# Four staging tiles for each projection output instead of two or three, and the second supertile's norm placed behind the first one's recurrence

## The chip, the cores and the metric

The kernel runs on all 8 cores of one Trainium2 chip. The batch has 8 sequences and each core takes one, with nothing exchanged between cores. The metric is the device time in microseconds of the slowest core. Differences below about 0.5% (some 5 us) are within what runs of this kernel differ by.

## What is computed

One decoder layer over a sequence of 4096 tokens with 1024 channels. Cut to what matters:

```python
hn = _rmsnorm(x, mix_norm_w)
aq, ak, av, ag, hq, hf, hi, hg = split(hn @ w_in, 8)         # eight blocks of 512 columns
attn = mixture of three dilated windows over rotary(aq), rotary(ak), av
f = lb + (1 - lb) * sigmoid(hf);  hkey = 1 - f;  hquery = silu(hq)
rec = chunked linear recurrence(hquery, hkey, hi, log f)      # 4 heads of 128
y_attn = _head_rmsnorm(attn, ...) * silu(ag)
y_hgrn = _head_rmsnorm(rec, ...) * silu(hg)
out = _rmsnorm(x + concat(y_attn, y_hgrn) @ w_out, final_norm_w)
```

## The kernel before

Three stages follow each other, written out by hand for each engine. The first (`*_p`, up to about 608 us on the core shown) makes all eight projections and the recurrence; the second (`*_b`) is the attention; the third (`*_c`) is the output projection with the last norm. The change lies in the first.

The first stage walks over 8 supertiles of 512 tokens. In each, TensorE makes 32 projections of 8 matmuls (`proj`, L437 and L435), in the order F and Q (four heads each, alternating), V, aq, ak, av, G, ag, four of each, into a ring of three PSUM banks `pp`. Between them it puts the small matmuls of the recurrence: the transpose of the decayed keys (`k_tr`, L455), the products inside a chunk (`intra`, L465 and L468), the state's update (`state_in`, L478), the outputs (`outputs`, L490 and L491) and the sum for the head norm (`norm_sum`, L499). Behind G 2, G 3, ag 0 and ag 1 it transposes the next supertile's normed input (`x_tr`, L446).

ScalarE moves most results out of PSUM, in program order. It copies the queries and keys into the tiles `qst` and `kst` (`queries_a` L623, `keys_a` L616), the values into `vst` (`values_a` L633) and writes the SiLU of the gate into `sgA` (`gate_a` L609). GpSimd writes the gated outputs of the recurrence to `yh` (`gated` L987). From these tiles SyncE's queue stores to scratch in HBM: the ring of `qst`, `kst`, `vst` and `yh` has two tiles each, that of `sgA` three. Before a tile is written again, the engine waits until the store from it has landed. SyncE's stores are in one fixed order too: queries, keys, then a wait for all of these stores, the two loads `RT` of the parts to be rotated, the values, then the recurrence's outputs, then the gates.

Between the copies, on the same ScalarE, stand the recurrence's functions: `decays` (L666, L669, L674), `keys_t` (L681, it frees the PSUM tile `ptr` for the next transpose), `square` (L688, which `norm_sum` waits for) and `norm` (L697, L699).

The next supertile's input norm is in three parts: VectorE sums the squares of its four tiles (`x_square`, L789), ScalarE makes the reciprocal root (`x_rstd`, L566 and L570), VectorE multiplies (`x_norm`, L798). For supertile 1 the squares stand behind the recurrence's last states of supertile 0 and ahead of `scale(0, 1)` (L895), which frees the PSUM tile that `outputs(0, 3)` needs. For the later supertiles they stand ahead of the supertile.

The weights (16 MB in float32) are loaded once, during supertile 0, by GpSimd's queue, which converts them; the x tiles of supertile 1 stand in that queue too, ahead of the weights G and ag.

Of the kernel before, what the change touches and what calls it, by code (L numbers as in the profile page):

```python
# [7 lines left out]
BF16 = mybir.dt.bfloat16  # L8
I32 = mybir.dt.int32
AF = mybir.ActivationFunctionType  # L10
ALU = mybir.AluOpType
# [51 lines left out]
def build(S=4096):  # L63
# [28 lines left out]
    with stack:  # L92
        def sem(name):
            return stack.enter_context(nc.semaphore(name))
# [53 lines left out]
        SQ = sb("SQ", [128, 512], BF16)  # L148
        LNR = [sb(f"LNR{i}", [128, 512], F32) for i in range(2)]
        Y1 = [sb(f"Y1_{h}", [128, 512], F32) for h in H4]  # L150
        yh = [sb(f"yh{i}", [128, 512], BF16) for i in range(2)]
        qst = [sb(f"qst{i}", [128, 512], BF16) for i in range(2)]
        kst = [sb(f"kst{i}", [128, 512], BF16) for i in range(2)]
        vst = [sb(f"vst{i}", [128, 4, 192], BF16) for i in range(2)]
        sgA = [sb(f"sgA{i}", [128, 512], BF16) for i in range(3)]
        RT1 = sb("RT1", [128, 512], BF16)
        RT2 = sb("RT2", [128, 512], BF16)
        CS = sb("CS", [128, 2, 512], F32)
# [120 lines left out]
        s_Rr = sem("Rr")  # L279
        s_Y1 = sem("Y1")  # L280
        s_yh = sem("yh")
        s_yho = [sem(f"yho{i}") for i in range(2)]
        s_qst = sem("qst")
        s_qo = [sem(f"qo{i}") for i in range(2)]
        s_kst = sem("kst")
        s_ko = [sem(f"ko{i}") for i in range(2)]
        s_vst = sem("vst")
        s_vo = [sem(f"vo{i}") for i in range(2)]
        s_sgA = sem("sgA")
        s_sgo = [sem(f"sgo{i}") for i in range(3)]  # L290
        s_RT = sem("RT")
        s_rab = sem("rab")
        s_RO = sem("RO")
# [58 lines left out]
        def sp_p(e):  # L352
            e.dma_start(out=CST[:], in_=cst_d[:, 0:32]).then_inc(s_cst, 16)
            e.dma_start(out=tp[6], in_=cst_d[:, C_IDENT:C_IDENT + 256]).then_inc(s_itr, 16)
            for j in H4:
                e.dma_start(out=xt[j][:], in_=x_v[0][:, j, :]).then_inc(s_xt[j], 16)
            e.dma_start(out=mnw[:], in_=mnw_d).then_inc(s_mnw, 16)
            e.dma_start(out=tpi, in_=pos_d).then_inc(s_pos, 16)
            e.dma_start(out=RST[:], in_=cst_d[:, C_RST:C_RST + 512]).then_inc(s_rst, 16)

            for k, t in enumerate((cosc, sinc)):
                e.wait_ge(s_sin, k + 1)
                e.dma_start(out=cs_d[k].rearrange("f (g i) -> g f i", g=16), in_=t).then_inc(s_cso, 16)

            def load_tables(st):
                if st:
                    e.wait_ge(s_RO, 2 * st)
                else:
                    e.wait_ge(s_cso, 32)
                for k, t in enumerate((COS, SIN)):  # L370
                    e.dma_start(out=t, in_=bass.AP(cs_t, k * 8 * S + st * 512, [[0, 16], [S, 8], [1, 512]])).then_inc(s_cs, 16)

            def rotated_out(st):
                tsl = slice(st * 512, (st + 1) * 512)
                for k, t in enumerate((RO1, RO2)):
                    e.wait_ge(s_RO, 2 * st + k + 1)
                    e.dma_start(out=rot_v[:, 8 * k:8 * k + 8, tsl], in_=t[:]).then_inc(s_roo, 16)

            for st in range(NST):
                tsl = slice(st * 512, (st + 1) * 512)  # L380
                if st:
                    rotated_out(st - 1)
                    load_tables(st)
                for c in H4:
                    e.wait_ge(s_qst, 4 * st + c + 1)
                    e.dma_start(out=qk_d[c][:, tsl], in_=qst[c % 2][:]).then_inc(s_qo[c % 2], 16)
                for c in H4:
                    e.wait_ge(s_kst, 4 * st + c + 1)
                    e.dma_start(out=qk_d[4 + c][:, tsl], in_=kst[c % 2][:]).then_inc(s_ko[c % 2], 16)
                for b in range(2):  # L390
                    e.wait_ge(s_qo[b], 32 * (st + 1))
                    e.wait_ge(s_ko[b], 32 * (st + 1))
                if st:
                    e.wait_ge(s_rab, 4 * st)
                for k, t in enumerate((RT1, RT2)):
                    e.dma_start(out=t[:], in_=rot_v[:, 8 * k:8 * k + 8, tsl]).then_inc(s_RT, 16)
                for j in H4:
                    n = 4 * st + j
                    e.wait_ge(s_vst, n + 1)
                    e.dma_start(out=v_d[n * 128:(n + 1) * 128, :], in_=vst[j % 2][:].rearrange("p c e -> p (c e)")).then_inc(s_vo[j % 2], 16)  # L400
                def recurrence_out(h):
                    e.wait_ge(s_yh, 4 * st + h + 1)
                    e.dma_start(out=yh_d[h][:, tsl], in_=yh[h % 2][:]).then_inc(s_yho[h % 2], 16)

                def gate_out(c):
                    e.wait_ge(s_sgA, 4 * st + c + 1)
                    e.dma_start(out=sg_d[c][:, tsl], in_=sgA[(4 * st + c) % 3][:]).then_inc(s_sgo[(4 * st + c) % 3], 16)
# [155 lines left out]
        def act_p(e):  # L563
# [40 lines left out]
            def gate_a(st, c):  # L604
                n = 4 * st + c
                t = proj_of(st, "ag", c)
                if n >= 3:
                    e.wait_ge(s_sgo[n % 3], 16 * (n // 3))
                e.activation(out=sgA[n % 3][:], in_=t, func=AF.Silu).then_inc(s_sgA, 1)  # L609

            def keys_a(st, c):
                n = 4 * st + c
                t = proj_of(st, "ak", c)
                if n >= 2:
                    e.wait_ge(s_ko[n % 2], 16 * (n // 2))
                e.activation(out=kst[n % 2][:], in_=t, func=AF.Copy).then_inc(s_kst, 1)  # L616

            def queries_a(st, c):
                n = 4 * st + c
                t = proj_of(st, "aq", c)  # L620
                if n >= 2:
# [13 lines left out]


            def first_keys_queries():
                for b in range(2):
                    e.wait_ge(s_qo[b], 16 * NST)
                    e.wait_ge(s_ko[b], 16 * NST)  # L640
# [71 lines left out]
            for st in range(NST):  # L712
# [63 lines left out]
        def dve_p(e):  # L776
# [138 lines left out]
            for st in range(NST):  # L915
# [24 lines left out]
                masked(st, 3)  # L940
                states(st, 3)
                if st == 0:
                    for j in H4:
                        x_square(st + 1, j)
                scale(st, 1)
                if more:
                    x_norm(st + 1, 0)
                    x_norm(st + 1, 1)
                scale(st, 2)
                scale(st, 3)  # L950
                if more:
                    x_norm(st + 1, 2)
                    x_norm(st + 1, 3)
# [3 lines left out]
        def pool_p(e):  # L957
# [23 lines left out]
            def gated(st, h):  # L981
                i = 4 * st + h
                e.wait_ge(s_Y1, i + 1)
                e.wait_ge(s_SG, i + 1)
                if i >= 2:
                    e.wait_ge(s_yho[i % 2], 16 * (i // 2))
                e.tensor_tensor(out=yh[i % 2][:], in0=Y1[h][:], in1=SG[:, h, :], op=ALU.mult).then_inc(s_yh, 1)  # L987

            def rotate(st):
                n = 4 * st  # L990
# [243 lines left out]
        def sp_b(e):  # L1234
# [10 lines left out]
            for b in range(3):  # L1245
                e.wait_ge(s_sgo[b], 16 * ((4 * NST + 2 - b) // 3))
            for b in range(2):
                e.wait_ge(s_yho[b], 32 * NST)
            for s in range(8):
                if s < 7:  # L1250
                    if s:
# [376 lines left out]
```

## Time and profile before

| | us |
|---|---|
| median of 3 runs | 1045.84 (1043.95 to 1048.16) |
| the profiled execution's own time | 1048.85 |
| its span on the slowest core (core 1) | 1047.3 |
| spans of cores 0 to 7 | 1041.1, 1047.3, 1046.4, 1041.8, 1039.7, 1034.3, 1044.7, 1039.5 |

Busy shares of the span on core 1: TensorE 86%, ScalarE 59%, VectorE 58%, GpSimd 40%. By 40 equal slices, TensorE is busy for 60 to 80% in the slices of supertile 0 and over 90% in those of supertiles 1 to 6. The page's lines 4 and 5 name who released whom; here the table of waits and the timelines by engine are read, since the change works at single waits. In a timeline a row gives the start in us, the duration in us, the engine, the line, the operation with output and inputs, the count and, in brackets, the idle time ahead of it with what ended it.

### The profile page before, as it was taken

How to read it: one execution, taken by the hardware profiler on the slowest of the kernel's cores; microseconds unless marked ns; L12 is line 12 of the kernel's file. 1: busy time of each engine (PE TensorE's matmuls, PEld its weight loads, DVE VectorE, ACT ScalarE, POOL GpSimd, SP SyncE). 2: the span in 40 equal slices, each digit the busy share in tenths (PEclk: the TensorE clock that was granted, in tenths of full speed). 3: DMA queues.
4: the chain of work that ended last, by engine and by line, in shares of the span. 5: the costliest groups of instructions: out<-in, count | busy, mean ns of one | idle time of the engine just before them, and what ended most of it. 6: DMA issues, size and time to landing. Idle time of an engine off the chain costs nothing.

```text
span 1047.3 us, 20351 instructions; the slowest of 8 cores (1034.3 to 1047.3 us)
## 1 busy us (share of the span) xinstructions
PE 898.4 (86%) x5792; PEld 474.5 (45%) x5792; DVE 610.3 (58%) x888; ACT 618.5 (59%) x992; POOL 418.7 (40%) x522
## 2 busy tenths in 40 slices
PE   1776989989999999999998978777689889699897
PEld 1333435445444454444543445544456555444333
DVE  5156365375464654664616447567468779656566
ACT  2344556456555674565654569677688988734443
POOL 5114244544445244452443646464453764600000
PEclk9998999999999999999998979787799999989999
DMA  9993521414124134142123464465585480169987
GB/s 172 162 196 85 129 59 66 152 36 141 62 72 131 46 95 118 51 152 46 66 72 101 137 169 122 118 167 130 148 190 147 107 206 17 45 234 316 292 294 280
DMA packets 126651, 139.56 MB, mean 133 GB/s; under 512 B 67152, under 2 KB 108752, under 8 KB 126032
## 3 DMA queue, kind: packets, MB, share of 16 engines
q1 hardware_dynamic: 107392, 111.65, 36.6%
q0 software_dynamic: 9024, 10.49, 6.6%
q10 hardware_dynamic: 10128, 16.12, 5.6%
q8 instruction: 52, 0.85, 0.3%
q14 instruction: 55, 0.45, 0.2%
HBM read 104.42 MB, written 42.21 MB: 140 GB/s over the span
## 4 chain that ended last, share of the span: by engine, by line
PE 46%; DMA 17%; issue 11%; ACT 10%; DVE 10%; POOL 2%; SPq 1%; ACTq 1%; DVEq 0%; POOLq 0%
PE pp L437 18%; PE pO L1308 6%; PE psc L1289 5%; PE pp L435 5%; DMA W_aq<-w_in 4%; PE pc L1516 3%; PE pc L1518 3%; ACT P L1336 3%; DMA yh_scr<-yh 2%; DMA yhl<-yh_scr 2%; DVE CUM L834 2%; DMA wso<-w_out 2%; DMA zt<-x 2%; POOL yh L987 2%; DVE acc L1394 2%
## 5 line engine op out<-in xcount | busy, mean ns | idle before, releaser
L1336 ACT ACTIVATE P<-psc 128x1024 bf16<-128x1024 f32 (+2 forms) x128 | 114.9, 953 | 24.0 <-PE psc L1289 23.8
L1289 PE MATMUL psc<-qTb,kTb 64*128 64x128 bf16 (+1 forms) x936 | 110.5, 364 | 13.0 <-ACT P L1336 8.1
L1462 POOL TENSOR_SCALAR_AFFINE_SELECT P<-P 128x512 bf16<-128x512 bf16 x128 | 88.5, 694 | 76.0 <-ACT P L1336 76.0
L1308 PE MATMUL pO<-P,V 128*128 128x128 bf16 (+1 forms) x752 | 103.6, 311 | 9.0 <-POOL P L1464 9.0
L979 POOL TENSOR_TENSOR qdec<-QS,E 128x512 bf16<-128x512 f32 x32 | 43.4, 1356 | 139.7 <-ACT E L669 105.4
L1308 PEld LDWEIGHTS pO<-P,V 128*128 128x128 bf16 x752 | 77.9, 129 | 34.7 <-issue 32.2
L826 DVE CAST Vt<-pp 128x512 bf16<-128x512 f32 x32 | 21.3, 684 | 118.8 <-PE pp L435 118.8
L971 POOL TENSOR_SCALAR stB<-stS,gt 128x128 bf16<-128x128 f32 x96 | 56.3, 602 | 84.6 <-DVE stS L888 84.4
L987 POOL TENSOR_TENSOR yh<-Y,SG 128x512 bf16<-128x512 f32 x32 | 47.3, 1491 | 93.3 <-ACT SG L602 67.2
L1516 PE MATMUL pc<-WO,yT 128*128 128x512 bf16 x256 | 67.7, 388 | 11.8 <-DMA yhl<-yh_scr 7.1
L1464 POOL TENSOR_SCALAR_AFFINE_SELECT P<-P 128x512 bf16<-128x512 bf16 x112 | 76.1, 680 | 0.0
L1289 PEld LDWEIGHTS psc<-qTb,kTb 64*128 64x128 bf16 x936 | 50.7, 124 | 54.1 <-issue 36.9
L1530 ACT ACTIVATE junkc<-zt 128x1024 bf16<-128x1024 f32 x32 | 33.8, 1057 | 66.0 <-DVE zt L1557 66.0
L437 PE MATMUL pp<-hnT,W_aq 128*128 128x512 bf16 x256 | 65.4, 407 | 6.7 <-DVE Vt L826 5.5
L1557 DVE TENSOR_TENSOR zt<-pc,zt 128x512 f32<-128x512 f32 x64 | 42.3, 687 | 46.1 <-PE pc L1518 23.4
L437 PE MATMUL pp<-hnT,W_F 128*128 128x512 bf16 x256 | 62.9, 390 | 7.1 <-ACT sgA L609 3.8
L1518 PE MATMUL pc<-WO,yhl 128*128 128x512 bf16 x256 | 67.5, 387 | 0.0
L437 PE MATMUL pp<-hnT,W_Q 128*128 128x512 bf16 x256 | 62.2, 387 | 3.4 <-DMA W_Q<-w_in 3.4
L1400 DVE TENSOR_TENSOR accF<-pO,acc 128x1024 f32<-128x1024 f32 x32 | 39.1, 1222 | 42.3 <-PE pO L1308 42.3
L789 DVE SCALAR_TENSOR_TENSOR hn<-xt 128x1024 bf16<-128x1024 f32 x32 | 48.2, 1505 | 26.2 <-PE ptr L446 16.2
L437 PE MATMUL pp<-hnT,W_ak 128*128 128x512 bf16 x256 | 62.3, 387 | 0.0
L1411 DVE SCALAR_TENSOR_TENSOR Y1b<-accF,CST,Rrb 64x512 f32<-64x512 f32 x64 | 60.4, 944 | 2.7 <-ACT Rrb L1357 1.7
(139 smaller groups left out, 1843.5 us busy)
## 6 DMA issues: line engine op xcount, KB each, us to landing
zt<-x SPq DMA_DIRECT2D x32, 512.0 KB, 8.3
out<-zt SPq DMA_DIRECT2D x32, 512.0 KB, 5.5
xt<-x ACTq DMA_DIRECT2D x24, 512.0 KB, 5.0
V<-v_scr SPq DMA_DIRECT2D x14, 768.0 KB, 8.9
v_scr<-vst SPq DMA_DIRECT2D x32, 192.0 KB, 2.0
qk_scr<-qst SPq DMA_DIRECT2D x32, 128.0 KB, 1.8
qk_scr<-kst SPq DMA_DIRECT2D x32, 128.0 KB, 1.8
yh_scr<-yh SPq DMA_DIRECT2D x32, 128.0 KB, 3.9
```

The lines of the kernel that those rows point to most:

```text
L435: ins = e.matmul(out=pp[b][:], lhsT=act[:, dc, u * 128:(u + 1) * 128], rhs=W[k][:, dc, :], start=(dc == 0), stop=(dc == 7))
L437: ins = e.matmul(out=pp[b][:], lhsT=W[k][:, dc, u * 128:(u + 1) * 128], rhs=act[:, dc, :], start=(dc == 0), stop=(dc == 7))
L971: e.tensor_scalar(out=stB[i % 2][:, c, :], in0=src, scalar1=gt[:, h, c:c + 1], scalar2=None, op0=ALU.mult).then_inc(s_stB, 1)
L987: e.tensor_tensor(out=yh[i % 2][:], in0=Y1[h][:], in1=SG[:, h, :], op=ALU.mult).then_inc(s_yh, 1)
L1289: ins = e.matmul(out=t[:, hh, col:col + w], lhsT=kTb[s % 2][hp, ks], rhs=qTb[s % 2][hp, qs], start=True, stop=True)
L1308: ins = e.matmul(out=pO[G % 2][:, hh, oc], lhsT=vb[:, hh * 64:hh * 64 + 128], rhs=prob(gp)[:, hh, col:col + w], start=g in opens and n_ == ...
L1336: e.activation(out=cols_of(prob(g)[:], g), in_=cols_of(psc[ring_of_unit[g] % 2][:], g), func=AF.Exp, scale=0.125).then_inc(s_exp, 1)
L1411: e.scalar_tensor_tensor(out=Y1b[hp, :], in0=accF[n % 2][hp, hh, :], scalar=CST[hp, C_AW + c:C_AW + c + 1], in1=Rrb[hp, :], op0=ALU.mult, ...
L1462: ins = e.affine_select(out=same, in_=same, pattern=[[0, 2], [0, 2], [1, 128]], compare_op=ALU.is_ge, fill=0.0, base=0, channel_multiplier=-1)
L1464: ins = e.affine_select(out=after, in_=after, pattern=[[0, 2], [0, nafter], [-1, 128]], compare_op=ALU.is_ge, fill=0.0, base=0, channel_mu ...
L1516: e.matmul(out=pc[i % 8][:], lhsT=yT[:, c, n * 128:(n + 1) * 128], rhs=WO[:, c, cols], start=(c == 0), stop=False)
L1518: ins = e.matmul(out=pc[i % 8][:], lhsT=yhl[st % 2][:, h, j * 128:(j + 1) * 128], rhs=WO[:, 4 + h, cols], start=False, stop=(h == 3))
```

## The change

The tiles `yh`, `qst`, `kst` and `sgA` are four each, one for each head or column block, with a semaphore each for their stores. An engine that writes one now waits for the store of the supertile before. `vst` stays at two. In supertile 0 the sums of squares of supertile 1 are split into two pairs around `scale(0, 1)`, `x_rstd(1)` moves behind `norm(0, 3)` and `x_norm(1, 0)`, `x_norm(1, 1)` move behind `scale(0, 3)`.

```diff
-        yh = [sb(f"yh{i}", [128, 512], BF16) for i in range(2)]
-        qst = [sb(f"qst{i}", [128, 512], BF16) for i in range(2)]
-        kst = [sb(f"kst{i}", [128, 512], BF16) for i in range(2)]
+        yh = [sb(f"yh{i}", [128, 512], BF16) for i in range(4)]
+        qst = [sb(f"qst{i}", [128, 512], BF16) for i in range(4)]
+        kst = [sb(f"kst{i}", [128, 512], BF16) for i in range(4)]
         vst = [sb(f"vst{i}", [128, 4, 192], BF16) for i in range(2)]
-        sgA = [sb(f"sgA{i}", [128, 512], BF16) for i in range(3)]
+        sgA = [sb(f"sgA{i}", [128, 512], BF16) for i in range(4)]
...
-                for b in range(2):
-                    e.wait_ge(s_qo[b], 32 * (st + 1))
-                    e.wait_ge(s_ko[b], 32 * (st + 1))
+                for c in H4:
+                    e.wait_ge(s_qo[c], 16 * (st + 1))
+                    e.wait_ge(s_ko[c], 16 * (st + 1))
...
             def queries_a(st, c):
                 n = 4 * st + c
                 t = proj_of(st, "aq", c)
-                if n >= 2:
-                    e.wait_ge(s_qo[n % 2], 16 * (n // 2))
-                e.activation(out=qst[n % 2][:], in_=t, func=AF.Copy).then_inc(s_qst, 1)
+                if st:
+                    e.wait_ge(s_qo[c], 16 * st)
+                e.activation(out=qst[c][:], in_=t, func=AF.Copy).then_inc(s_qst, 1)
...
                 norm(st, 1)
-                if more:
+                if more and st:
                     x_rstd(st + 1)
...
                 norm(st, 3)
+                if st == 0:
+                    x_rstd(st + 1)
...
                 if st == 0:
-                    for j in H4:
-                        x_square(st + 1, j)
+                    x_square(st + 1, 0)
+                    x_square(st + 1, 1)
                 scale(st, 1)
-                if more:
+                if st == 0:
+                    x_square(st + 1, 2)
+                    x_square(st + 1, 3)
+                elif more:
                     x_norm(st + 1, 0)
                     x_norm(st + 1, 1)
                 scale(st, 2)
                 scale(st, 3)
+                if st == 0:
+                    x_norm(st + 1, 0)
+                    x_norm(st + 1, 1)
                 if more:
                     x_norm(st + 1, 2)
                     x_norm(st + 1, 3)
```

Keys, gates and the recurrence's outputs are changed in the same way as the queries.

VectorE at the end of supertile 0, before: the last state, the squares of supertile 1 (`hn,ss<-xt`), the scaling of heads 1 to 3 (`Y_1` to `Y_3`) and the norms (`hn<-xt,rstd`).

```order
L888 SCALAR_TENSOR_TENSOR stC<-stS,gt,pkv 128x128
L789 SCALAR_TENSOR_TENSOR hn,ss<-xt 128x1024 x4
L895 SCALAR_TENSOR_TENSOR Y_1<-po,nHW,LNR 128x512
L798 SCALAR_TENSOR_TENSOR hn<-xt,rstd,mnw_sb 128x1024 x2
L895 SCALAR_TENSOR_TENSOR Y_2<-po,nHW,LNR 128x512
L895 SCALAR_TENSOR_TENSOR Y_3<-po,nHW,LNR 128x512
L798 SCALAR_TENSOR_TENSOR hn<-xt,rstd,mnw_sb 128x1024 x2
```

The same place after:

```order
L891 SCALAR_TENSOR_TENSOR stC<-stS,gt,pkv 128x128
L792 SCALAR_TENSOR_TENSOR hn,ss<-xt 128x1024 x2
L898 SCALAR_TENSOR_TENSOR Y_1<-po,nHW,LNR 128x512
L792 SCALAR_TENSOR_TENSOR hn,ss<-xt 128x1024 x2
L898 SCALAR_TENSOR_TENSOR Y_2<-po,nHW,LNR 128x512
L898 SCALAR_TENSOR_TENSOR Y_3<-po,nHW,LNR 128x512
L801 SCALAR_TENSOR_TENSOR hn<-xt,rstd,mnw_sb 128x1024 x4
```

Two of the squares moved behind `Y_1`, and two of the norms behind `Y_3`.

ScalarE from `norm(0, 1)` to `norm(0, 3)` in supertile 0, before: `lnr` and `rstd` are `x_rstd(1)`, `vst` the third and fourth copy of values, `SQ` the squares of heads 2 and 3.

```order
L697 ACTIVATE LNR<-pa,CST 128x512
L699 ACTIVATE LNR<-LNR 128x512
L566 ACTIVATE lnr<-ss,CST 128x4
L570 ACTIVATE rstd<-lnr 128x4
L633 ACTIVATE vst<-pp 128x4x2x64
L688 ACTIVATE SQ<-po 128x512
L633 ACTIVATE vst<-pp 128x4x2x64
L697 ACTIVATE LNR<-pa,CST 128x512
L699 ACTIVATE LNR<-LNR 128x512
L688 ACTIVATE SQ<-po 128x512
L697 ACTIVATE LNR<-pa,CST 128x512
L699 ACTIVATE LNR<-LNR 128x512
```

After:

```order
L698 ACTIVATE LNR<-pa,CST 128x512
L700 ACTIVATE LNR<-LNR 128x512
L633 ACTIVATE vst<-pp 128x4x2x64
L689 ACTIVATE SQ<-po 128x512
L633 ACTIVATE vst<-pp 128x4x2x64
L698 ACTIVATE LNR<-pa,CST 128x512
L700 ACTIVATE LNR<-LNR 128x512
L689 ACTIVATE SQ<-po 128x512
L698 ACTIVATE LNR<-pa,CST 128x512
L700 ACTIVATE LNR<-LNR 128x512
L566 ACTIVATE lnr<-ss,CST 128x4
L570 ACTIVATE rstd<-lnr 128x4
```

The pair `lnr`, `rstd` moved behind the last norm of the recurrence. TensorE's order is the same in both kernels.

## Rows read from the trace of the kernel before

**Rows 1.** Waits of TensorE, 57 to 125 us: total us, times, longest us.

```profile
PE pa L499 <- ACT SQ L688: 8.3, 2, 5.8
PE ptr L455 <- ACT kT L681: 5.8, 1, 5.8
```

**Rows 2.** Timeline of TensorE, supertile 0.

```profile
67.84 1.89 PE L437 MATMUL pp<-hnT,W_ak 128*128 128x512 bf16 x8
...
75.53 0.59 PE L455 MATMUL ptr<-identb,kinv 128*128 128x128 bf16 x4 [5.79 <-ACT kT L681]
...
101.91 0.59 PE L499 MATMUL pa<-SQ,onesb 128*128 128x512 bf16 x1 [5.79 <-ACT SQ L688]
...
103.21 3.20 PE L437 MATMUL pp<-hnT,W_G 128*128 128x512 bf16 x8
106.25 0.38 PE L499 MATMUL pa<-SQ,onesb 128*128 128x512 bf16 x1
...
109.92 0.61 PE L446 MATMUL ptr<-identb,hn 128*128 128x128 bf16 x8
```

**Rows 3.** Timeline of ScalarE, supertile 0; last row from supertile 3.

```profile
73.08 0.60 ACT L623 ACTIVATE qst<-pp 128x512 bf16<-128x512 f32 x1 [8.76 <-DMA qk_scr<-qst]
...
85.64 0.60 ACT L616 ACTIVATE kst<-pp 128x512 bf16<-128x512 f32 x1 [5.40 <-DMA qk_scr<-kst]
...
99.99 0.30 ACT L566 ACTIVATE lnr<-ss,CST 128x4 f32<-128x4 f32 x1 [6.16 <-DVE hn L789]
...
107.56 0.63 ACT L699 ACTIVATE LNR<-LNR 128x512 f32<-128x512 f32 x1
...
303.19 0.60 ACT L616 ACTIVATE kst<-pp 128x512 bf16<-128x512 f32 x1 [1.28 <-PE pp L437]
```

**Rows 4.** Timeline of VectorE, supertile 0.

```profile
94.44 1.23 DVE L789 SCALAR_TENSOR_TENSOR hn<-xt 128x1024 bf16<-128x1024 f32 x1
...
100.82 2.48 DVE L798 SCALAR_TENSOR_TENSOR hn<-xt,rstd,mnw_sb 128x1024 bf16<-128x1024 f32 x2 [0.26 <-ACT rstd L570]
```

**Rows 5.** Busy by stretch; the column behind POOL is the granted clock.

```profile
100.00:105.00 5.00, 3.09 (x14) 1.61 (x15) 3.79 (x4) 3.81 (x8) 0.00 (x0) 0.50 0.23 82
```

**Rows 6.** Timeline of TensorE, supertile 3, where no store is waited for.

```profile
293.92 1.89 PE L437 MATMUL pp<-hnT,W_ak 128*128 128x512 bf16 x8
...
312.83 0.38 PE L499 MATMUL pa<-SQ,onesb 128*128 128x512 bf16 x1 [0.65 <-ACT SQ L688]
...
315.50 0.38 PE L499 MATMUL pa<-SQ,onesb 128*128 128x512 bf16 x1
```

**Rows 7.** Stores issued at 61.5, 63.2, 79.3 and 92.1 us: size, us to landing.

```profile
qk_scr<-qst SPq DMA_DIRECT2D x1, 128.0 KB, 11.5
...
qk_scr<-qst SPq DMA_DIRECT2D x1, 128.0 KB, 11.4
...
qk_scr<-kst SPq DMA_DIRECT2D x1, 128.0 KB, 6.2
...
v_scr<-vst SPq DMA_DIRECT2D x1, 192.0 KB, 3.9
```

**Rows 8.** Timeline of SyncE's queue, supertile 0.

```profile
90.76 1.20 SPq L396 DMA_DIRECT2D RT<-qk_scr  x2
```

**Rows 9.** The last weights' issue (first and last start) and their landing.

```profile
L1014 POOL DMA_DIRECT2D W_ag<-w_in x2: 782/787/792, 25.3 to 26.0; - x2
...
DMA to landing us min/median/max: 50.0/57.0/64.0
```

**Rows 10.** The last x tile of supertile 1: issue, and us to landing.

```profile
23.18 0.63 POOL L1012 DMA_DIRECT2D xt<-x  x1 [0.20 <-issue]
...
xt<-x POOLq DMA_DIRECT2D x1, 512.0 KB, 55.2
```

**Rows 11.** Waits of TensorE, 125 to 612 us.

```profile
PE pp L437 <- ACT sgA L609: 3.8, 6, 1.1
PE pa L499 <- ACT SQ L688: 3.0, 7, 0.7
```

More of the change, by code:

```diff
@@ L281, in build @@
         s_yh = sem("yh")
-        s_yho = [sem(f"yho{i}") for i in range(2)]
+        s_yho = [sem(f"yho{i}") for i in range(4)]
         s_qst = sem("qst")
-        s_qo = [sem(f"qo{i}") for i in range(2)]
+        s_qo = [sem(f"qo{i}") for i in range(4)]
         s_kst = sem("kst")
-        s_ko = [sem(f"ko{i}") for i in range(2)]
+        s_ko = [sem(f"ko{i}") for i in range(4)]
         s_vst = sem("vst")
@@ L289, in build @@
         s_sgA = sem("sgA")
-        s_sgo = [sem(f"sgo{i}") for i in range(3)]
+        s_sgo = [sem(f"sgo{i}") for i in range(4)]
         s_RT = sem("RT")
@@ L385, in sp_p @@
                     e.wait_ge(s_qst, 4 * st + c + 1)
-                    e.dma_start(out=qk_d[c][:, tsl], in_=qst[c % 2][:]).then_inc(s_qo[c % 2], 16)
+                    e.dma_start(out=qk_d[c][:, tsl], in_=qst[c][:]).then_inc(s_qo[c], 16)
                 for c in H4:
                     e.wait_ge(s_kst, 4 * st + c + 1)
-                    e.dma_start(out=qk_d[4 + c][:, tsl], in_=kst[c % 2][:]).then_inc(s_ko[c % 2], 16)
-                for b in range(2):
-                    e.wait_ge(s_qo[b], 32 * (st + 1))
-                    e.wait_ge(s_ko[b], 32 * (st + 1))
+                    e.dma_start(out=qk_d[4 + c][:, tsl], in_=kst[c][:]).then_inc(s_ko[c], 16)
+                for c in H4:
+                    e.wait_ge(s_qo[c], 16 * (st + 1))
+                    e.wait_ge(s_ko[c], 16 * (st + 1))
                 if st:
@@ L402, in recurrence_out @@
                     e.wait_ge(s_yh, 4 * st + h + 1)
-                    e.dma_start(out=yh_d[h][:, tsl], in_=yh[h % 2][:]).then_inc(s_yho[h % 2], 16)
+                    e.dma_start(out=yh_d[h][:, tsl], in_=yh[h][:]).then_inc(s_yho[h], 16)
                 def gate_out(c):
                     e.wait_ge(s_sgA, 4 * st + c + 1)
-                    e.dma_start(out=sg_d[c][:, tsl], in_=sgA[(4 * st + c) % 3][:]).then_inc(s_sgo[(4 * st + c) % 3], 16)
+                    e.dma_start(out=sg_d[c][:, tsl], in_=sgA[c][:]).then_inc(s_sgo[c], 16)
                 if st == NST - 1:
@@ L606, in gate_a @@
                 t = proj_of(st, "ag", c)
-                if n >= 3:
-                    e.wait_ge(s_sgo[n % 3], 16 * (n // 3))
-                e.activation(out=sgA[n % 3][:], in_=t, func=AF.Silu).then_inc(s_sgA, 1)
+                if st:
+                    e.wait_ge(s_sgo[c], 16 * st)
+                e.activation(out=sgA[c][:], in_=t, func=AF.Silu).then_inc(s_sgA, 1)
             def keys_a(st, c):
@@ L613, in keys_a @@
                 t = proj_of(st, "ak", c)
-                if n >= 2:
-                    e.wait_ge(s_ko[n % 2], 16 * (n // 2))
-                e.activation(out=kst[n % 2][:], in_=t, func=AF.Copy).then_inc(s_kst, 1)
+                if st:
+                    e.wait_ge(s_ko[c], 16 * st)
+                e.activation(out=kst[c][:], in_=t, func=AF.Copy).then_inc(s_kst, 1)
             def queries_a(st, c):
@@ L620, in queries_a @@
                 t = proj_of(st, "aq", c)
-                if n >= 2:
-                    e.wait_ge(s_qo[n % 2], 16 * (n // 2))
-                e.activation(out=qst[n % 2][:], in_=t, func=AF.Copy).then_inc(s_qst, 1)
+                if st:
+                    e.wait_ge(s_qo[c], 16 * st)
+                e.activation(out=qst[c][:], in_=t, func=AF.Copy).then_inc(s_qst, 1)
             def values_a(st, j):
@@ L637, in first_keys_queries @@
             def first_keys_queries():
+                for c in H4:
+                    e.wait_ge(s_qo[c], 8 * NST)
+                    e.wait_ge(s_ko[c], 8 * NST)
                 for b in range(2):
-                    e.wait_ge(s_qo[b], 16 * NST)
-                    e.wait_ge(s_ko[b], 16 * NST)
                     e.wait_ge(s_vo[b], 16 * NST)
@@ L984, in gated @@
                 e.wait_ge(s_SG, i + 1)
-                if i >= 2:
-                    e.wait_ge(s_yho[i % 2], 16 * (i // 2))
-                e.tensor_tensor(out=yh[i % 2][:], in0=Y1[h][:], in1=SG[:, h, :], op=ALU.mult).then_inc(s_yh, 1)
+                if st:
+                    e.wait_ge(s_yho[h], 16 * st)
+                e.tensor_tensor(out=yh[h][:], in0=Y1[h][:], in1=SG[:, h, :], op=ALU.mult).then_inc(s_yh, 1)
             def rotate(st):
@@ L1243, in gates @@
                 e.dma_start(out=sgl[n % 2][:], in_=sg_d[c][:, t0:t0 + 512]).then_inc(s_sgl[n % 2], 16)
[L1245 to L1248, printed above, removed]
+            for c in H4:
+                e.wait_ge(s_sgo[c], 16 * NST)
+                e.wait_ge(s_yho[c], 16 * NST)
             for s in range(8):
```

## The prediction

> **What bounds the kernel now.** I read the table of waits of TensorE first, since it is busy for most of the span, and read it by supertile, because a mean over the stage hides where it waits. In supertile 0, between 57 and 125 us, it waits 5.8 us once for `keys_t` (the transposed keys' tile) and 8.3 us in two waits for `square` [rows 1]. In supertiles 1 to 7 none of the waits on ScalarE's stores is long: six waits for the gate's copy are 3.8 us together [rows 11]. So what the change can give back lies mostly in supertile 0.
>
> Then I followed each of the three back, on ScalarE's timeline. The first: ScalarE stands 8.76 us at the third copy of queries, until the store of the first has landed, and `decays` and `keys_t` are queued behind it; TensorE stops at 69.7 and goes on at 75.53 [rows 2, 3]. The second: it stands 5.40 us at the third copy of keys, with `square(0, 0)` behind it [rows 3]; this gives the shorter of the two `square` waits, 8.3 − 5.8 = 2.5 us [rows 1]. The third is no store: ScalarE stands 6.16 us at `x_rstd(1)` until VectorE has summed four tiles of squares (first one at 94.44), with the values' copy and `square(0, 2)` behind it; TensorE waits 5.79 us, until 101.91 [rows 2 to 4]. All three are on TensorE's own path, and TensorE's order never leaves it time to make up.
>
> A second view gives the whole loss. From the first projection of ak to the last head's norm sum supertile 0 takes 106.25 − 67.84 = 38.4 us [rows 2]; the same instructions take 315.50 − 293.92 = 21.6 us in supertile 3 [rows 6]. The difference is 16.8 us. The three waits are 14.1 us of it [rows 1]. The rest, 2.7 us, is mostly the clock: after the wait of 5.79 us that ends at 101.91 the norm sum takes 0.59 us where it takes 0.38 at 106.25, and the eight matmuls of G 0 take 3.20 us where those of ak 0 take 1.89 [rows 2]; the granted clock of that stretch is 0.50, which is 1.2 GHz [rows 5].
>
> **The change, part by part.** All times are of core 1, the slowest in the profiled execution; its own time is 1048.85 us, 3.0 above the median of the runs, 1045.84. I take what is gained off the median.
>
> *Queries and keys in four tiles, the norm of supertile 1 moved: −16.8 us gross.* With no wait for a store and no wait for the squares, the stretch runs at supertile 3's pace. TensorE's and ScalarE's instructions are the same ones, so nothing is added to their work. The weights are no limit: the last lands at 26.0 + 64.0 = 90.0 us [rows 9], and ag, which needs it, comes at about 96 by this pace.
>
> *What is late next: the values' copy, +4.6 us.* The values keep two tiles, and their stores stand in SyncE's queue behind a wait for all stores of queries and keys and behind the two loads `RT`. Before, this was hidden: the third copy of values stood behind the wait for the squares. Now it is early. The fourth copy of keys ends at 303.19 + 0.60 − 293.92 = 9.9 us after ak 0 [rows 3, 6], so at 77.7, and its store goes out then, while weights still stream. A store of the same size issued at 79.3 took 6.2 us to land [rows 7], so 84.0. The two loads take SyncE 1.20 us [rows 8], so the first values' store goes out at 85.3. One issued just after the weights' end took 3.9 us [rows 7]; that would be 89.2, and as it goes out while weights are still moving I take their end, 90.0. TensorE would reach `norm_sum(0, 2)` at 67.84 + 312.83 − 293.92 = 86.75 [rows 6]; it gets it when the third values' copy and `square(0, 2)` are done, some 1.4 us after the tile is free (before, `norm_sum` follows the end of `x_rstd` by that much [rows 2, 3]), so at 91.4. That is 4.6 us late. The bounds: none, if the stores are fast (all landing in 2 us less each), and 10 us, if each takes the 11.5 us of the first store [rows 7] in place of 6.2.
>
> *The clock after that wait, +0.8 us.* The waits of 5.79 us were followed by the half clock, the one of 2.5 us was not; 4.6 lies between, so half of the some 1.7 us that G 0 and its neighbours lost [rows 2]; bounds 0 and 1.7.
>
> *Squares in two pairs, on VectorE: nothing.* The x tiles land at 23.8 + 55.2 = 79.0 [rows 10], and the squares would start at about 94.44 − 9.4 = 85 [rows 4]. `scale(0, 1)` stands behind two squares of 1.4 us each and itself takes under 1 us, so the tile for `outputs(0, 3)` is free at about 88.7, under cover of the values' wait until 91.4. Without that cover it would cost about 1.9 us against 86.75. The third and fourth square end by 91.5, under the same cover.
>
> *`x_rstd(1)` behind the last norm, +0.7 us.* Before, TensorE goes from the last norm sum (106.25) to the first transpose of supertile 1 (109.92) in 3.7 us without waiting [rows 2]. Now that transpose needs the last `norm` (it ends 1.9 us after the sum's start, at 107.56 + 0.63 [rows 3]), `x_rstd` (0.6 us) and one product of 1.24 us [rows 4], with the hops 4.3 us. Bounds: 0.3 (hops overlap) and 2 (the table load of the gates, which `x_rstd` now delays, reaches the next transposes).
>
> *Gates in four tiles: −3.8 us.* The fourth gate's copy no longer waits for a store, and TensorE's second F of the next supertile gets its bank [rows 11]. All six waits go; nothing else is due in that place. Bounds: −1.9, if half reappears at the next wait for keys or values, and −4.5 with what stands behind.
>
> *Outputs of the recurrence in four tiles: nothing.* GpSimd waits less, but what follows it (the rotation) is needed by nobody for tens of us; its stores go out sooner, which is part of the gates' gain.
>
> *Sum:* −16.8 + 4.6 + 0.8 + 0.7 − 3.8 = −14.5 us. The stages behind work relative to the start of the attention and shift with it. 1045.84 − 14.5 = 1031.3; I say 1031.5.
>
> **The rivals.** *The values' wait does not come.* If the stores of queries, spread out earlier, leave the keys' last store to land in about 2 us, only the 1.9 us of `scale(0, 1)` remain: −16.8 + 1.9 + 0.7 − 3.8 = −18.0, or 1028. For it speaks that the load on the queue falls off after 75 us; against it the 6.2 us of a store issued at 79.3 [rows 7].
>
> *The stores stack up.* Eight stores now go out within 17 us, while the weights stream. If each is served behind the one ahead of it, the last of the keys lands with the end of the weights at 90 and the values' store at about 91.3 + 3.9 = 95.2 [rows 7 to 9]; the wait is then 5.2 us longer and the half clock certain (+0.9): −14.5 + 6.1 = −8.4, or 1037.5. Against it: the two first stores, issued 1.7 us apart, took 11.5 and 11.4 us and so landed 1.6 us apart [rows 7]; their delays overlapped. The Trainium skill, "DMA: Bandwidth & Descriptors", section "Queues, rings and completion order", says that each DMA engine goes round the queues that have work, a packet of descriptors at a time; by it every further store would wait for its own turn behind a packet of weights. By that rule the time is this rival's 1037.5, by the rows the forecast's.
>
> *The gain is given back.* The attention stage's start is earlier but something there, or another core, sets the end. The cores' spans differ by 13 us, and any one may be the slowest in a run; but each has the same program and the same weight stream. About −2 us, or 1044.
>
> *Slower.* The x tiles of supertile 1 share the weights' queue, and VectorE takes its instructions in order. If the stores that now go out earlier held that queue up, two squares would stand waiting with `scale(0, 1)` behind them, and with it `outputs(0, 3)` and TensorE. It starts to cost when the tiles land after about 88.6 (91.4 less two squares), 9.6 us later than now [rows 10]. To end 5.2 us slower than before, the tiles must land 14.5 + 5.2 = 19.7 us later still, at 108: then 1051. Against it: the stores ahead of that point hold 1 MB, as before, and only their time changes.
>
> **How the numbers follow.** The forecast has 0.60, the values' wait missing 0.16, the stores stacked 0.14, the gain given back 0.06, slower 0.04. The forecast's own bounds (values 0 to 10, in likely parts 2 to 8, clock 0 to 1.7, the gates ±1.5, the slowest core another one, which has longer gate waits) make 1027 to 1036. The range takes in the second and third case and goes from 1025 to 1038.5. What a measurement of this kernel can tell from no change is about 0.5%, 5.2 us, so between 1040.6 and 1051.1. Faster: 0.60 + 0.16 + 0.14 and a little of the rest, 0.92. Same: 0.05. Slower: 0.03.
>
> **What would show it.** In the profile after, ScalarE's idle rows at `qst` and `kst` in supertile 0 are gone; the one at `lnr` (L566) is under 1 us; in their place stands one at the third `vst`, released by the store of the first, some 4 to 5 us, and TensorE waits about as long at a norm sum near 91. TensorE has no 5.8 us wait for `kT`. The first F of supertile 1 starts some 11 us earlier than now. From 125 us on no wait for `sgA` stands in TensorE's table. The stretch from the attention's start to the end is as long as before, within 3 us. The prediction is wrong if the values' wait is under 2 or over 8 us, if the clock falls at another place, or if the last part of the kernel becomes longer.

## The result, and the profile after

The changed kernel takes 1033.39 us (median), against 1047.0 for the kernel before in the same session; the ratio is 0.9871, with a 95% interval of 0.9838 to 0.9903. In a later session it was 0.9898 (0.9844 to 0.9953). So the change makes the kernel 1.0 to 1.3% faster, 10.7 to 13.5 us. I had forecast 1031.5, 14.3 us faster. (Now and then an execution on either kernel is some per cent longer, with one die at a lower clock; ratios here leave those out on both sides, medians do not.)

The profiled execution took 1032.89 us; core 3 is the slowest with a span of 1031.4. The waits of TensorE in supertile 0 on that core, as total us, times and longest us, answer to [rows 1]:

```profile
PE pa L499 <- ACT SQ L689: 6.1, 1, 6.1
PE ptr L455 <- DVE kinv L860: 1.6, 1, 1.6
PE ptr L446 <- DVE hn L801: 0.4, 1, 0.4
```

The wait for `kT` is gone, two waits for `SQ` have become one, and that one is as long as the longest before (6.1 against 5.8 us). TensorE's timeline shows where (answers to [rows 2]):

```profile
66.44 1.89 PE L437 MATMUL pp<-hnT,W_ak 128*128 128x512 bf16 x8
...
90.81 0.58 PE L499 MATMUL pa<-SQ,onesb 128*128 128x512 bf16 x1 [6.11 <-ACT SQ L689]
...
92.10 2.98 PE L437 MATMUL pp<-hnT,W_G 128*128 128x512 bf16 x8
94.92 0.38 PE L499 MATMUL pa<-SQ,onesb 128*128 128x512 bf16 x1
...
99.16 0.61 PE L446 MATMUL ptr<-identb,hn 128*128 128x128 bf16 x8 [0.41 <-DVE hn L801]
```

It is the third norm sum again, as before, but by ScalarE's timeline the cause is another one (answers to [rows 3]):

```profile
89.47 0.60 ACT L633 ACTIVATE vst<-pp 128x512 bf16<-128x512 f32 x1 [7.06 <-DMA v_scr<-vst]
89.96 0.59 ACT L689 ACTIVATE SQ<-po 128x512 bf16<-128x512 f32 x1
...
96.76 0.28 ACT L566 ACTIVATE lnr<-ss,CST 128x4 f32<-128x4 f32 x1
```

No copy of queries or keys has idle time for a store, and `lnr` has none for the squares. Instead ScalarE stands 7.06 us at the third copy of values, until the store of the first has landed. SyncE's queue tells why that store is late (start us, us from the first issue to the last, count):

```profile
70.30 6.34 SPq L389 DMA_DIRECT2D qk_scr<-kst  x4
81.60 1.20 SPq L396 DMA_DIRECT2D RT<-qk_scr  x2
82.90 8.86 SPq L400 DMA_DIRECT2D v_scr<-vst  x4
```

The last keys' store goes out at 76.3, the rotary loads wait until it has landed at 81.5, and the first values' store stands behind them until 82.9.

TensorE's table from 115 to 600 us has no wait for the gate's copy in front of a projection (answers to [rows 11]; 3.8 us on core 1 before, 5.9 as a mean over the cores between supertile 0 and the attention):

```profile
PE ptr L455 <- DVE kinv L860: 10.9, 6, 1.8
PE ptr L455 <- ACT kT L682: 4.8, 1, 4.8
PE pp L437 <- DVE Vt L829: 4.1, 7, 1.2
PE pa L499 <- ACT SQ L689: 3.3, 6, 1.4
```

The slowest core is another one in each execution, and the cores' spans spread by 13 us, so the gain is told apart by stretch, with means over the eight cores of a profiled execution. The stretches are cut at the first matmul of ak in supertile 0, the first F of supertile 1 and the first scores of the attention.

| mean over cores, us | to ak 0 | ak 0 to F of supertile 1 | supertiles 1 to 7 | attention to end | span |
|---|---|---|---|---|---|
| before | 66.5 | 50.6 | 486.9 | 437.8 | 1041.8 |
| after | 65.9 | 42.9 | 481.9 | 435.0 | 1025.7 |

The second column is the change's work in supertile 0, −7.7 us; the third the gates', −5.0 us. The first and the last column hold nothing that was changed. In the executions of the other kernels below the last lies between 433.8 and 437.5 whatever was edited, so most of its 2.8 us here can be the spread of executions. That leaves 12.7 us for the two columns in the middle, between the two measured gains of 13.5 and 10.7.

### The profile page after: what moved, and what is told of

Same layout as the page of the kernel before. It is cut to its first block, busy times and chain, and to the rows that moved or that the text cites. A ratio compares the mean times of both kernels' runs of the same rounds, so it can differ in the third digit from the quotient of the medians.

```text
span 1031.4 us, 20383 instructions; the slowest of 8 cores (1018.4 to 1031.4 us)
## 1 busy us (share of the span) xinstructions
PE 894.1 (87%) x5792; PEld 472.8 (46%) x5792; DVE 614.2 (60%) x888; ACT 619.8 (60%) x992; POOL 426.6 (41%) x522
## 4 chain that ended last, share of the span: by engine, by line
PE 54%; DMA 12%; DVE 11%; issue 10%; ACT 9%; SPq 1%; ACTq 1%; DVEq 0%; POOL 0%; POOLq 0%
PE pp L437 28%; PE pO L1316 7%; PE psc L1297 6%; DMA zt<-x 5%; PE pp L435 4%; ACT P L1344 4%; DVE CUM L837 2%; DMA W_Q<-w_in 2%; DMA v_scr<-vst 2%; DMA wso<-w_out 1%; DVE zt L1556 1%; PE ptr L446 1%; DVE Y1b L1419 1%; DVE acc L1402 1%; PE pc L1524 1%
## 5 line engine op out<-in xcount | busy, mean ns | idle before, releaser
L996 POOL TENSOR_TENSOR yh<-Y,SG 128x512 bf16<-128x512 f32 x32 | 50.3, 1599 | 68.1 <-ACT SG L602 68.1
L437 PE MATMUL pp<-hnT,W_aq 128*128 128x512 bf16 x256 | 68.4, 422 | 4.4 <-DVE Vt L829 4.4
L1419 DVE SCALAR_TENSOR_TENSOR Y1b<-accF,CST,Rrb 64x512 f32<-64x512 f32 x64 | 61.5, 960 | 2.7 <-ACT Rrb L1365 1.7
```

Source lines behind the costliest of these rows:

```text
L437: ins = e.matmul(out=pp[b][:], lhsT=W[k][:, dc, u * 128:(u + 1) * 128], rhs=act[:, dc, :], start=(dc == 0), stop=(dc == 7))
L996: e.tensor_tensor(out=yh[h][:], in0=Y1[h][:], in1=SG[:, h, :], op=ALU.mult).then_inc(s_yh, 1)
L1419: e.scalar_tensor_tensor(out=Y1b[hp, :], in0=accF[n % 2][hp, hh, :], scalar=CST[hp, C_AW + c:C_AW + c + 1], in1=Rrb[hp, :], op0=ALU.mult, ...
```

## The experiments

The two halves of the change (tiles and norm) were tried each alone, then the new wait was attacked in two ways. The table has the same stretches, mean over cores, with TensorE's wait at norm sums in supertile 0, for the gates, and ScalarE's for the values' stores in supertile 0. The ratio is to the kernel before, on the same chip.

| us | ak 0 to F | supertiles 1 to 7 | wait SQ | wait sgA | ScalarE at vst | ratio |
|---|---|---|---|---|---|---|
| before | 50.6 | 486.9 | 8.4 | 5.9 | 0.0 | 1 |
| norm moved only | 44.9 | 486.2 | 4.5 | 5.3 | 2.6 | 0.9959 |
| tiles only | 43.0 | 482.2 | 6.0 | 0.0 | 0.2 | 0.9897 |
| after (both) | 42.9 | 481.9 | 5.7 | 0.0 | 6.8 | 0.9871 |
| gates and outputs only | 49.8 | 481.3 | 8.7 | 0.0 | 0.0 | 0.9976 |
| after, two output tiles | 42.8 | 481.0 | 5.5 | 0.0 | 6.5 | not known |
| after, values' stores first | 37.5 | 481.1 | 1.6 | 0.0 | 3.1 | 0.9857 |
| four values' tiles, norm moved | 37.1 | 482.3 | 0.0 | 0.0 | 0.0 | 0.9864 |
| four values' tiles, norm not moved | 42.3 | 481.8 | 5.8 | 0.0 | 0.0 | 0.9908 |
| both attacks, norm moved | 37.6 | 478.8 | 0.0 | 0.0 | 0.0 | 0.9885 |
| the same, scaling first | 36.6 | 482.6 | 0.2 | 0.0 | 0.0 | 0.9877 |

The ratios go by the slowest core and are uncertain by some 3 to 6 us either way, so most rows' ratios are not told apart from each other. The first stretch is steadier and is what tells theories apart: its mean was 42.9 us in both executions of the changed kernel, and the cores of the first one lie between 42.2 and 43.4 us. In the kernel before they are wider apart, from 48.3 to 52.5.

**The norm moved alone.** The kernel before with the edit of `x_rstd`, the squares and `x_norm`.

```diff
-                if more:
+                if more and st:
                     x_rstd(st + 1)
...
                 norm(st, 3)
+                if st == 0:
+                    x_rstd(st + 1)
```

> The kernel before with the norm of supertile 1 moved, and all tiles as before. Theory (each late thing is hidden by the next): the waits for the stores of queries and keys stay, the 5.8 us wait at the third norm sum goes, and in its place comes a shorter one for the values' store, some 2 us, as the stores now go out at the end of the weights' stream. Gain 3 to 5 us against before. Rival (the norm move is worth its whole 5.8 us and 1.7 us of half clock by itself): gain 7 us. Rival (the move is worth nothing, all comes from the tiles): 0.

Ratio 0.9959 (0.9924 to 0.9995): 4 us, but the interval goes from under 1 to 8 us and does not shut out the rival's 7. The stretch is 5.7 us shorter, between the theory's 3 to 5 and the rival's 7. Part of that is not the edit's: TensorE's wait for `kT`, which stands ahead of everything that was moved, is 1.5 us here in the mean over the cores and 3.0 before (1.6 with the gates alone changed, below). What the rows do show is the theory's mechanism. ScalarE has no idle time at `lnr`, but stands at the store of keys and then, shorter, at the store of values:

```profile
78.24 0.60 ACT L616 ACTIVATE kst<-pp 128x512 bf16<-128x512 f32 x1 [5.59 <-DMA qk_scr<-kst]
89.50 0.60 ACT L633 ACTIVATE vst<-pp 128x512 bf16<-128x512 f32 x1 [1.37 <-DMA v_scr<-vst]
```

These rows are of core 4, the slowest; over the cores the values' wait is 2.6 us in the mean and 4.5 on core 6. That it is shorter than in the changed kernel because the waits ahead of it have moved the copy to 89.5 us, near the end of the weights' stream, is argued and not tried.

**The tiles alone.** The changed kernel with the norm's three parts in their old places (the reverse of the diff above, and of the one on VectorE).

> The changed kernel with the norm of supertile 1 in its old place, four tiles each as changed. Theory: the waits for queries and keys go (8.3 us and some 1.3 us of half clock), those for the gates go (3.8 us), the 5.8 us wait behind the squares stays and hides the values' store: TensorE waits 6 to 8 us at the third norm sum, some by each cause. As the values' store asks for nearly the same 6 us as the squares, the kernel is only 0 to 2 us slower than the changed one. Rival (the parts add up): 5 to 7 us slower than the changed one.

Ratio 0.9897 (0.9865 to 0.9929), and the stretch is 43.0 us against 42.9 with the norm moved as well. So in the stretch the norm's move adds nothing to the tiles, and the rival (the parts add up, 5 to 7 us) falls. (The ratios differ by 2.7 us, within their intervals.) Both causes stand behind each other in this trace, on ScalarE of core 2:

```profile
86.48 0.30 ACT L566 ACTIVATE lnr<-ss,CST 128x4 f32<-128x4 f32 x1 [6.17 <-DVE hn L790]
87.67 0.60 ACT L633 ACTIVATE vst<-pp 128x512 bf16<-128x512 f32 x1 [0.55 <-DMA v_scr<-vst]
```

The 6.17 us for the squares cover all but 0.55 us of the wait for the values' store.

**The gates and outputs alone.** The kernel before with four `sgA` and four `yh`.

```diff
-                if n >= 3:
-                    e.wait_ge(s_sgo[n % 3], 16 * (n // 3))
+                if st:
+                    e.wait_ge(s_sgo[c], 16 * st)
```

> The kernel before with four tiles for the gates and for the recurrence's outputs, all else as before. Theory: TensorE's waits for the gate's copy (5.9 us mean over the cores) go, supertile 0 up to the first F of supertile 1 stays at 50.6 us (mean), and the stretch from there to the attention is 5 us shorter. Gain 4 to 6 us. Rival (the time comes back as a longer wait for the values' store, whose wait in supertiles 1 to 7 is 4.0 us on ScalarE): gain under 2 us.

The waits for `sgA` are gone and supertiles 1 to 7 take 481.3 us in place of 486.9, which is 5.6 us shorter and so the whole of what the changed kernel gains in that column (5.0). The output tiles were changed along with the gates' here; the next run takes them away again. The ratio is 0.9976 (0.9948 to 1.0003), or 2.5 us, less than the 4 to 6 expected and not told from nothing by its interval. The stretch is shown; how much of it reaches the slowest core is not.

**Two output tiles again.** The changed kernel with `yh` back at two, a control for the kernels below, which need the room.

```diff
-                if st:
-                    e.wait_ge(s_yho[h], 16 * st)
-                e.tensor_tensor(out=yh[h][:], in0=Y1[h][:], in1=SG[:, h, :], op=ALU.mult).then_inc(s_yh, 1)
+                if i >= 2:
+                    e.wait_ge(s_yho[i % 2], 16 * (i // 2))
+                e.tensor_tensor(out=yh[i % 2][:], in0=Y1[h][:], in1=SG[:, h, :], op=ALU.mult).then_inc(s_yh, 1)
```

> The changed kernel with two tiles again for the recurrence's outputs. Theory: GpSimd waits for their stores again, some 20 us in sum over the stage, and nobody waits for GpSimd: TensorE's table has no wait for sgA and the stretches are those of the changed kernel within 1 us (mean over the cores). Rival (the gates' stores, queued behind the outputs', are late again): TensorE waits 2 us or more for sgA.

GpSimd's table has its waits back (to 600 us):

```profile
POOL yh L996 <- DMA yh_scr<-yh: 23.2, 14, 3.5
```

and both stretches are those of the changed kernel within 1 us, with no wait for `sgA`. The third and fourth output tile are worth nothing in these stretches; 23.2 us of waiting on GpSimd cost TensorE nothing. The one execution that could be compared, 1032.09 us, gives no ratio.

**Four tiles for the values.** The changed kernel with four `vst` and two `yh`.

```diff
-        vst = [sb(f"vst{i}", [128, 4, 192], BF16) for i in range(2)]
+        vst = [sb(f"vst{i}", [128, 4, 192], BF16) for i in range(4)]
...
-                if n >= 2:
-                    e.wait_ge(s_vo[n % 2], 16 * (n // 2))
+                if st:
+                    e.wait_ge(s_vo[j], 16 * st)
```

> The changed kernel with four tiles for the values as well, and two again for the recurrence's outputs, which makes the room. Theory (the new wait of 6.1 us at the third norm sum is for a values' tile whose store has not landed): ScalarE's idle row at the third values' copy is gone, TensorE waits at most 2 us there (for the scaling of head 1 behind two squares), no half clock follows, and the kernel is 5 to 7 us faster than the changed one. Rival (the squares on VectorE would hold TensorE as long): TensorE still waits 5 us, same time. Rival (two tiles of outputs bring the gates' waits back): 3 us of the gain is lost again and stands as waits for sgA.

Ratio 0.9864 (0.9816 to 0.9912), and in a second session, beside the changed kernel, with this expectation:

> Four tiles for the values, two for the outputs, norm moved, once more beside the changed kernel. Theory (5.7 us of wait and some 0.7 us of half clock on every core, so on the slowest too): 4 to 7 us faster than the changed kernel. Rival (the slowest core is set by what comes behind, the cores' spans spread by 15 us in any run): under 2 us.

0.9847 (0.9776 to 0.9917) there, the changed kernel 0.9898. In both executions profiled the stretch is 37.1 us, 5.8 us shorter than after, and on every core it is 37.1 to 37.3. TensorE's waits in supertile 0:

```profile
PE po L490 <- DVE Y L898: 1.8, 1, 1.8
PE ptr L455 <- DVE kinv L860: 1.6, 1, 1.6
PE ptr L446 <- DVE hn L801: 0.4, 1, 0.4
```

So the wait of 6 us was for a values' tile, and the 1.8 us under it is the scaling of head 1 behind two squares, which the prediction had priced at 1.9 "without that cover". The ratios do not confirm the size: 0.9864 against the changed kernel's 0.9871 in the first sessions is under 1 us, not the 5 to 7 expected, and 0.9847 against 0.9898 in the second is 5 us (the medians of the executions that the ratios use are 1029.0 and 1033.9), with overlapping intervals both times. The 5.8 us of the stretch are shown, their worth on the slowest core is not settled. The gates' waits did not come back.

**The changed kernel again**, as the measure for these.

> The changed kernel itself, unaltered, on the chip of the next two. Its ratio to the kernel before is within the interval measured first, 0.984 to 0.990.

0.9898 (0.9844 to 0.9953); the stretch is 42.9 us, the same to 0.1 us.

**The values' stores first in the queue.** The changed kernel, with `vst` at two, and this block moved ahead of the wait for all stores of queries and keys.

```diff
+                for j in H4:
+                    n = 4 * st + j
+                    e.wait_ge(s_vst, n + 1)
+                    e.dma_start(out=v_d[n * 128:(n + 1) * 128, :], ...)
                 for c in H4:
                     e.wait_ge(s_qo[c], 16 * (st + 1))
                     e.wait_ge(s_ko[c], 16 * (st + 1))
```

> The changed kernel with the values' four stores ahead of the wait for all stores of queries and keys and of the two rotary loads in SyncE's queue, in every supertile. The values keep two tiles. Theory (the store is late because it is queued behind that wait): the first values' store goes out at its copy, some 3.5 us earlier, and lands 3 to 5 us earlier, so ScalarE waits 2 to 4 us in place of 7; the small waits for it in later supertiles go as well (2 to 4 us on ScalarE in sum, under 1 us on TensorE). 3 to 4 us faster than the changed kernel. Rival (the weights' stream alone makes it land at 89 whatever its issue): same time as the changed kernel.

Ratio 0.9857 (0.9813 to 0.99), which is not told apart from the changed kernel's 0.9871. The stretch is 37.5 us, 5.4 us shorter than after, more than the 3 to 4 expected. The queue and ScalarE on core 6:

```profile
79.29 8.11 SPq L393 DMA_DIRECT2D v_scr<-vst  x4
87.87 1.58 SPq L400 DMA_DIRECT2D RT<-qk_scr  x2
```

```profile
84.82 0.60 ACT L633 ACTIVATE vst<-pp 128x512 bf16<-128x512 f32 x1 [2.60 <-DMA v_scr<-vst]
```

With the first keys' store at nearly the same moment (70.1 us here, 70.3 there), the values' store goes out 3.6 us earlier than in the changed kernel (82.9) and has landed 4.7 us earlier (ScalarE goes on at 84.8 against 89.5), while weights are still landing. Of the 4.7 us, 1.1 are a shorter way: 5.5 us from issue to landing, where it took 6.5 behind the two rotary loads. So its lateness was its place in SyncE's queue, and the rival that the weights alone hold it until 89 falls. No byte and no tile was added for this.

**Four values' tiles with the norm not moved.**

> Four tiles for values, queries, keys and gates, two for the outputs, and the norm of supertile 1 in its old place. Theory (the norm's move is worth nothing while the values' store is late and its whole price once it is not): the stretch from ak 0 to the first F of supertile 1 takes 43 us against 37.1 with the norm moved, TensorE waits 5.8 us at the third norm sum behind the squares, and the kernel is 5 to 7 us slower than the one with the norm moved. Rival (the move is worth nothing in any case, as VectorE has time): 37 us, same time.

The stretch is 42.3 us against 37.1 with the norm moved, 5.2 us; ScalarE's row:

```profile
87.79 0.30 ACT L566 ACTIVATE lnr<-ss,CST 128x4 f32<-128x4 f32 x1 [6.16 <-DVE hn L790]
```

Ratio 0.9908 (0.9878 to 0.9938), 4.6 us above the 0.9864 with the norm moved, a little under the 5 to 7 expected and with overlapping intervals. In the stretch the same edit of the norm that is worth 0.1 us with two values' tiles is worth 5.2 us with four.

**Both attacks, and the scaling first.** First both edits together:

> Four tiles for the values, two for the outputs, norm moved, and the values' stores ahead of the rotary loads in SyncE's queue. Theory: both edits take away the same wait, so together they give what four values' tiles give alone, 37 us for the stretch and 1.0 us at most behind it. Same time as with the four tiles alone, within 2 us. Rival (the rotary loads, now later, hold something up: the rotation, or the last supertile's queries): slower by 2 us or more.

On seven cores the stretch is 37.1 us, as with four values' tiles alone: both take away the same wait, and nothing is gained by both. The mean is 37.6 because core 1 needs 41.3. There TensorE waits 1.8 us for the scaling of head 1 and, 0.6 us after it has gone on, 1.8 us for the weights of G; the half clock follows, and G 0 takes 3.44 us in place of 1.89. Ratio 0.9885 (0.983 to 0.994). Then `scale(0, 1)` moved ahead of all squares:

```diff
                 if st == 0:
+                    scale(st, 1)
                     x_square(st + 1, 0)
                     x_square(st + 1, 1)
-                scale(st, 1)
+                else:
+                    scale(st, 1)
```

> As the kernel with both edits (four tiles for values, two for outputs, the values' stores first in SyncE's queue), and the scaling of head 1 ahead of all four squares of supertile 1 on VectorE. Theory: the 1.8 us that TensorE still waits for that scaling goes, and nothing else becomes late; the stretch from ak 0 to the first F of supertile 1 takes 35.5 to 36 us in place of 37.6. Rival (the squares, now later, hold up the reciprocal root and the first transpose of supertile 1): TensorE waits 2 us more there, 37.5 us or more.

On five cores the stretch is 35.8 us, as expected, and the 1.8 us are gone. On the other three (2, 4 and 7) it is 37.4, 37.4 and 38.8. On core 7 TensorE's timeline shows what is late there:

```profile
85.66 1.89 PE L437 MATMUL pp<-hnT,W_G 128*128 128x512 bf16 x8 [3.44 <-DMA W_G<-w_in]
```

The weights for G have not landed. (Cores 2 and 4 wait 2.1 us for them.) On that core TensorE reaches them at 82.2, which is before they are there, so this place is then bound by the weights' stream. Ratio 0.9877 (0.9829 to 0.9926), no better than without this edit. The version I would keep is the one with four values' tiles (0.9864 and 0.9847 in two sessions, against 0.9871 and 0.9898 for the changed kernel) or, nearly as short in its stretch, the one with the values' stores first (0.9857); the intervals of the slowest core do not separate the two.

## Why the prediction was right, and where its sizes were off

*The loss in supertile 0 is three waits on ScalarE's stores and squares, and the half clock after the long ones.* Right. In the profile after, ScalarE's waits for stores of queries and keys (12.3 us mean over the cores before) are 0, and TensorE's wait for `kT` (3.0 us mean, 5.8 on the core predicted) is gone.

*The values' copy is late next.* Right in mechanism and moment: foreseen is the third norm sum at 91.4 us, after it stands at 90.81. Two terms behind it were off and met by chance. The keys' last store took 5.2 us where 6.2 was taken, and the values' store went out at 82.9, not 85.3; but it took 6.5 us, where 3.9 was taken from a store issued after the weights' end. I had then put in the weights' end, 90.0. The store landed close to it, at 89.4, but the run with the values' stores first shows that the weights' end is not what holds it.

The size was too small. Counted from ak 0, the third norm sum stands at 90.81 − 66.44 = 24.4 us, against 312.83 − 293.92 = 18.9 in supertile 3 [rows 6]; that is 5.5 us late, where 4.6 was forecast. The wait itself is 6.1 us (5.7 in the mean over the cores), as supertile 3 has a wait of 0.65 us in that place which the prediction's reference took in. And ScalarE's idle row is 7.06 us, not 4 to 5: it stands from 82.4, TensorE only from 84.7.

*The half clock after it, 0.8 us.* Too low, and by a wrong step. The granted clock of 88 to 91 us on core 3 is 0.50, and from 91 to 95 it is 0.59 (the columns behind POOL are clock, DMA share and GB/s):

```profile
88.00:91.00 3.00, 0.19 (x1) 0.10 (x1) 0.87 (x2) 1.31 (x3) 0.00 (x0) 0.50 0.14 38
91.00:95.00 4.00, 4.00 (x18) 2.01 (x18) 0.75 (x1) 2.18 (x4) 0.00 (x0) 0.59 0.29 99
```

From that norm sum to the next it takes 94.92 − 90.81 = 4.11 us, against 2.67 in supertile 3 [rows 6]: 1.4 us. The prediction had taken half of 1.7 us, because 4.6 lay between a wait with the half clock behind it and one without. But a wait of that length cost no less. Core 5 of the same execution waited 4.27 us:

```profile
89.77 0.59 PE L499 MATMUL pa<-SQ,onesb 128*128 128x512 bf16 x1 [4.27 <-ACT SQ L689]
...
94.48 0.63 PE L499 MATMUL pa<-SQ,onesb 128*128 128x512 bf16 x1
```

From one norm sum to the next that is 4.71 us, 2.0 more than in supertile 3; core 2 waited 4.79 us and needs 4.71 as well.

*The squares in pairs cost nothing under cover, 1.9 us without.* Right; with the cover taken away TensorE waited 1.8 us.

*`x_rstd` behind the last norm, 0.7 us.* From the last norm sum to the first transpose of supertile 1 TensorE takes 99.16 − 94.92 = 4.24 us, against 3.67 before [rows 2]: 0.6 us, of which 0.41 are a wait. Nearly right.

*The gates, −3.8 us.* All the waits went, as forecast. The size was too small: I had read the wait on the slowest core alone, the mean was 5.9 us, and supertiles 1 to 7 are 5.0 us shorter.

*The stores stack up* and *the values' wait does not come.* Both did not happen. In the changed kernel the eight stores of queries and keys on core 3 took 9.3, 8.0, 8.0, 7.8, 6.4, 6.7, 6.0 and 5.2 us to land, each less or little more than the one before. The turn by turn service that the Trainium skill describes ("DMA: Bandwidth & Descriptors", "Queues, rings and completion order") does not show here as a whole turn for each further store of a queue. While these stores went out, what the DMA engines moved fell from 222 GB/s (70 to 75 us, core 3) to 141 (75 to 80); that this is why the later ones were quicker is not shown, and the first two values' stores, at 133 GB/s, again took 6.5 and 7.2 us.

*The sum.* For supertile 0, −16.8 + 4.6 + 0.8 + 0.7 = −10.7 us were forecast for core 1; from its 52.5 us to core 3's 43.2 it is −9.3 (core 1 itself goes to 43.4). With the measured sizes, −16.8 + 5.5 + 1.4 + 0.6 = −9.3 us, so the missing 1.4 us are the values' lateness (0.9) and the clock (0.6), less 0.1. With the gates the forecast was −14.5 and the stretches give −12.7, in the mean over the cores, which lost less in supertile 0 than core 1 to begin with (50.6 against 52.5 us). The two misses in opposite directions, the first stretch and the gates, partly cancel. The changed kernel's 1033.4 us lie inside the forecast's own bounds of 1027 to 1036, in their upper half.

*The first F of supertile 1 some 11 us earlier.* It is 10.7 us earlier on core 1, and 8.3 in the mean over the cores.

*The weights are no limit* held for the changed kernel. It no longer holds on every core once the values' wait is gone: TensorE waits for the weights of G on core 7 with the values' stores first (0.8 us), on core 1 with both edits (1.8) and on three cores of the last experiment (2.1 to 3.4).

What stays open: the gates' 5.6 us are plain in the stretch and gave only 2.5 us of ratio when made alone, with an interval from 5 to 0. The slowest of eight cores moves by up to 11 us from one execution to the next without any edit (1037.6 to 1048.7 us for the kernel before, in that session); whether the missing part is that spread or a loss behind, these runs don't tell.

## What to carry to other kernels

A wait on an in-order engine hides every wait queued behind it, so remove waits in your head one by one and ask after each which row is late next: here the same edit of the norm was worth 0.1 us of its stretch behind four tiles of queries and keys, and 5.2 us once the values had four as well. (In the kernel before it was 5.7 us, in part not its own.) Before buying tiles, look at the queue that empties them: the values' stores moved ahead of an unrelated wait in the queue gave as much as two more tiles. And count tiles only where somebody waits for the engine that fills them: GpSimd's 23.2 us of waiting for output tiles were free.

## What the runs showed of the hardware

A store of 128 KB issued before 81 us took 5.2 to 11.5 us to land while the weights streamed in (core 1 before, core 3 after), and one of 192 KB took 2.2 us once they had ended (core 3 after, issued near 90 us). Two stores issued 1.7 us apart under the stream landed 1.6 us apart: their delays overlapped rather than added.

The longest waits of TensorE in supertile 0, those of 3.83 to 6.49 us in the runs here, all came with half the clock (granted 0.50), which lasted beyond the wait's end. From one norm sum to the next this cost 1.4 us (core 3 after, a wait of 6.11 us) to 2.0 us (core 5 after, 4.27 us). Shorter ones of over 2 us came with it on some cores and not on others: the 3.44 us on core 7 of the last run did not, the 2.59 us on core 1 with the norm moved alone did. The single waits of 1.8 us for the scaling of head 1 did not on any of 23 cores; on the one core where a second of 1.8 us followed 0.6 us later, it did.
